# S5's input matrices built by GpSimd in place of VectorE, in a two-layer hybrid trunk on one core

**Trace summary.** One profiled execution on the slowest core, in us unless ns is written; L12 is line 12 of the kernel. 1 busy time (PEld: TensorE's weight loads), 2 busy tenths in 40 slices (PEclk: granted clock), 3 DMA queues, 4 the chain that ended last, 5 costly groups with the idle time before them and its releaser, 6 DMA issues.

```text
span 2582.9 us, 34756 instructions
## 1 busy us (share of the span) xinstructions
PE 2502.1 (97%) x13515; PEld 1987.8 (77%) x13515; DVE 1373.8 (53%) x2559; ACT 1134.7 (44%) x1726; POOL 1326.1 (51%) x818
## 2 busy tenths in 40 slices
PE   8988979999999999999999999999999999999999
PEld 6776757778777877788777887777887788888887
DVE  3789766987952226942421395579787312211112
ACT  5242355676545433324344422466755443322222
POOL 3432345464645664545555632554655457565655
PEclk9999999999999999999999999999999999999999
DMA  6241112232222353223322342222222225233342
GB/s 171 82 150 43 50 50 90 62 95 80 76 64 66 99 164 98 82 82 90 90 76 80 90 135 58 74 74 79 81 78 64 68 66 204 78 106 103 99 121 90
DMA packets 385666, 232.92 MB, mean 90 GB/s; under 512 B 29592, under 2 KB 371552, under 8 KB 383072
## 3 DMA queue, kind: packets, MB, share of 16 engines
q1 hardware_dynamic: 385136, 229.62, 29.9%
q10 hardware_dynamic: 368, 1.08, 0.1%
HBM read 213.88 MB, written 14.69 MB: 88 GB/s over the span
## 4 chain that ended last, share of the span: by engine, by line
PE 84%; DVE 11%; ACT 2%; issue 1%; POOL 1%; DMA 0%; ACTq 0%; SPq 0%; DVEq 0%; POOLq 0%
PE psum L1884 80%; PE psum L2214 2%; DVE scores L1436 2%; DVE top L1434 2%; POOL w_lo L774 1%; DVE xs L1250 0%; DVE scores L1418 0%; DVE search_i L1458 0%; POOL h_lo L782 0%; PE psum L2039 0%; ACT xs L1123 0%; DVE h_lo L1315 0%; PE psum L2318 0%; DVE scratch L1526 0%; POOL ssq L791 0%
## 5 line engine op out<-in xcount | busy, mean ns | idle before, releaser
L774 POOL TENSOR_TENSOR w_lo<-w_raw,w_hi 128x1024 fp32r<-128x1024 f32 (+2 forms) x408 | 905.9, 2221 | 1109.2 <-ACT w_hi L888 1109.0
L1884 PE MATMUL psum<-h_hi,w_hi 128*128 128x512 f32 x1984 | 793.1, 400 | 17.4 <-ACT h_hi L912 7.5
L888 ACT ACTIVATE w_hi<-w_raw 128x1024 fp32r<-128x1024 f32 (+2 forms) x408 | 397.3, 974 | 903.5 <-PE psum L1884 865.1
L1884 PE MATMUL psum<-h_lo,w_hi 128*128 128x512 f32 x1984 | 763.1, 391 | 0.9 <-POOL h_lo L782 0.9
L1884 PE MATMUL psum<-h_hi,w_lo 128*128 128x512 f32 x1984 | 514.6, 390 | 0.0
L1884 PEld LDWEIGHTS psum<-h_hi,w_hi 128*128 128x128 f32 x1984 | 373.4, 188 | 129.6 <-issue 39.5
L1884 PEld LDWEIGHTS psum<-h_lo,w_hi 128*128 128x128 f32 x1984 | 373.5, 188 | 78.3 <-issue 1.9
L1884 PEld LDWEIGHTS psum<-h_hi,w_lo 128*128 128x128 f32 x1984 | 373.5, 188 | 76.6
L1250 DVE TENSOR_TENSOR xs<-xs,psum 128x512 f32<-128x512 f32 x160 | 110.0, 687 | 333.7 <-PE psum L1884 322.8
L1884 PE MATMUL psum<-a_hi,w_hi 128*128 128x512 f32 x704 | 279.5, 397 | 6.5 <-DVE xs L1250 6.5
L1884 PE MATMUL psum<-a_lo,w_hi 128*128 128x512 f32 x704 | 274.6, 390 | 0.0
(11 more groups left out here) (333 smaller groups left out, 3061.6 us busy)
## 6 DMA issues: line engine op xcount, KB each, us to landing
w_raw<-in_w_ffn_in_dram SPq DMA_DIRECT2D x176, 512.0 KB, 3.7
w_raw<-in_w_ffn_out_dram SPq DMA_DIRECT2D x96, 384.0 KB, 3.1
w_raw<-in_w_in_dram SPq DMA_DIRECT2D x68, 512.0 KB, 3.7
w_raw<-in_w_out_dram SPq DMA_DIRECT2D x32, 512.0 KB, 3.6
x_half<-xs SPq DMA_DIRECT2D x8, 1024.0 KB, 6.3
xs<-x_half SPq DMA_DIRECT2D x8, 1024.0 KB, 7.2
w_raw<-in_w_ffn_out_dram SPq DMA_DIRECT2D x32, 256.0 KB, 2.6
out_dram<-mixed SPq DMA_DIRECT2D x8, 512.0 KB, 3.4
```

The costliest lines, as they stand in the source:

```text
L774: eng.tensor_tensor(w_lo(u, n), w_raw[:, u % 3, 0:n], w_hi[:, u % 2, 0:n].bitcast(F32), ALU.subtract).then_inc(sems["weights_ready"], 1)
L888: act(w_hi[:, u % 2, 0:n], w_raw[:, u % 3, 0:n], ACTF.Copy).then_inc(sems["hi_ready"], 1)
L1884: return eng.matmul(out_, lhsT, rhs, start=start, stop=stop, skip_group_check=True)
```

**Old kernel.**

- median of three runs: 2586.95 us
- profiled execution: 2584.79 us, span 2582.9 us
- TensorE busy: 2502.1 us (97%)
- VectorE busy: 1373.8 us (53%)
- ScalarE busy: 1134.7 us (44%)
- GpSimd busy: 1326.1 us (51%)
- chain that ended last: TensorE 84%, VectorE 11%, ScalarE 2%, GpSimd 1%

**Computes.**

```python
def s5_mixer(u, a_re, a_im, log_dt, b_re, b_im, c_re, c_im, d_skip, glu_w, glu_b):
    ...
    mag = jnp.exp(ar * dt)
    ang = ai * dt
    abr, abi = mag * jnp.cos(ang), mag * jnp.sin(ang)
    ...
    bbr = cr[..., None] * br - ci[..., None] * bi
    bbi = cr[..., None] * bi + ci[..., None] * br
    xr = jnp.einsum('blgp,gnp->blgn', uf, bbr)
    xi = jnp.einsum('blgp,gnp->blgn', uf, bbi)
    ...
    _, _, hr, hi = lax.associative_scan(combine, (a_r, a_i, xr, xi), axis=1)
    y = (jnp.einsum('blgn,gpn->blgp', hr, c_re.astype(f32))
         - jnp.einsum('blgn,gpn->blgp', hi, c_im.astype(f32))
         + d_skip.astype(f32)[None, None] * uf)
    y = jax.nn.gelu(y.reshape(bsz, seq, S5_WIDTH))
    y = y * jax.nn.sigmoid(y @ glu_w.astype(f32) + glu_b.astype(f32))

def reference(x, w_in, w_out, ...):
    for l in range(DEPTH):
        h = rmsnorm(x, norm_mix[l])
        proj = h @ w_in[l]
        ...
        mix = jnp.concatenate([y_a, y_b.astype(x.dtype), y_c], axis=-1)
        x = x + mix @ w_out[l]
        h = rmsnorm(x, norm_ffn[l])
        gate, up = jnp.split(h @ w_ffn_in[l], 2, axis=-1)
        x = x + (jax.nn.silu(gate) * up) @ w_ffn_out[l]
    return rmsnorm(x, norm_final)
```

**Change tried.** The four input steps of each layer leave VectorE's queue and enter GpSimd's, at the same places of the plan, except that in layer 0 the fifth step now stands with the sixth, behind S5's steps 4 and 5. GpSimd waits for a new semaphore, `set_made`, before the first. The second half's steps use `prep_tmp` in place of `Xt`, and the first of them waits until every unit counted so far is done. VectorE waits for `z_ready` ahead of the rotations.

```diff
@@ plan @@
                  ret[11:12] + s5[:1] + three[:2], s5[1:2] + ret[12:13] + three[2:4], ret[13:] + s5[2:3] + three[4:5],
-                 s5[3:4] + prep[4:5] + three[5:6], s5[4:6] + prep[5:], s5[6:7] + three[6:8], s5[7:9] + three[8:9],
+                 s5[3:4] + three[5:6], s5[4:6] + prep[4:], s5[6:7] + three[6:8], s5[7:9] + three[8:9],
@@ GpSimd @@
+            def link(ins):
+
+                ins.then_inc(sems["pool_chain"], 1)
+                eng.wait_ge(sems["pool_chain"], st.add("pool_chain"))
+
+            def inputs(l, n):
+
+                g, c = divmod(n, 4)
+                if n == 0:
+                    eng.wait_ge(sems["set_made"], l + 1)
+                    if l == 0:
+                        eng.wait_ge(sems["x1_stored"], 16)
+                if n == 4:
+                    eng.wait_ge(sems["unit_done"], st.now("units"))
+                zs = [P, 8, 4, 16]
+                za, zb = (prep_tmp[:, i, :].rearrange("p (m q e) -> p m q e", m=8, q=4) for i in range(2))
+                of_g = slice(4 * g, 4 * g + 4)
+                pr, pi = (pw[i][:, 0:8, of_g].unsqueeze(3).broadcast_to(zs) for i in range(2))
+                eng.tensor_tensor(za, pr, s5_bb[:, c, of_g, :].unsqueeze(1).broadcast_to(zs), ALU.mult)
+                link(eng.tensor_tensor(zb, pi, s5_bb[:, 1 - c, of_g, :].unsqueeze(1).broadcast_to(zs), ALU.mult))
+                for half in range(2):
+                    rows_ = slice(64 * half, 64 * half + 64)
+                    other = slice(16 * (1 - half), 16 * (1 - half) + 16)
+                    link(eng.memset(Z[g][rows_, c, :, :, other], 0.0))
+                    ins = eng.tensor_tensor(Z[g][rows_, c, :, :, 16 * half:16 * half + 16], za[rows_], zb[rows_],
+                                            ALU.add if c else ALU.subtract)
+                    if half == 0 or c == 0:
+                        link(ins)
+                if c:
+                    ins.then_inc(sems["z_ready"], 1)
+                    eng.wait_ge(sems["z_ready"], st.add("z_ready"))
+
             for step in PLAN:
                 what = step[0]
+                if what in GEMMS and step[3] < GEMMS[what]:
+                    st.add("units")
+                if what == "s5_prep" and step[2] not in (2, 3):
+                    inputs(*step[1:])
@@ VectorE @@
-            def inputs(g, c, place):
...
             def s5_prep(l, n):
 
-                if n == 0 and l == 0:
-                    eng.wait_ge(sems["x1_stored"], 16)
-                if n < 2:
-                    inputs(0, n, prep_tmp)
-                elif n == 2:
+                if n == 2:
+                    eng.wait_ge(sems["z_ready"], st.add("z_ready"))
                     first_rotation()
                     rotations(0, 0, 5, prep_tmp)
                 elif n == 3:
                     rotations(0, 5, 7, prep_tmp)
-                else:
-                    inputs(1, n - 4, Xt)
+                elif n == 5:
+                    st.add("z_ready")
```

More of the change, by code:

```diff
@@ L540, in mask @@
                 return (score[b] if b >= 2 else self.near)[:, first:last]
+        PR, PI = 20, 30
+        pw = [s5p[:, o:o + 9, :] for o in (PR, PI)]
         attention = {(l, h): Attention(l, h) for l in range(DEPTH) for h in range(2)}
@@ L577, in build_trunk @@
                  "out_stored0", "out_stored1", "out_stored2", "act_chain", "dve_chain", "pool_chain",
-                 "round_step", "score_full", "signs_ready", "probe_ready"] + [f"xtok_loaded{t}" for t in range(NB)]
+                 "set_made", "round_step", "score_full", "signs_ready", "probe_ready"] + [f"xtok_loaded{t}" for t in range(NB)]
         sems = {n: ctx.enter_context(nc.semaphore(n)) for n in names}
@@ L1606, in _ @@
             t1, t2, t3, t4, cr, ci, den = sp[11:18]
-            PR, PI = 20, 30
             RR, RI = 40, 48
@@ L1681, in s5_set @@
                     link(tt(s5_t[:, 1, :, :], cib, br, MUL))
-                    link(tt(s5_bb[:, 1, :, :], s5_t[:, 0, :, :], s5_t[:, 1, :, :], ADD))
-            zs, ys = [P, 8, 4, 16], [P, 4, 4, 32]
-            pw = [s5p[:, o:o + 9, :] for o in (PR, PI)]
+                    tt(s5_bb[:, 1, :, :], s5_t[:, 0, :, :], s5_t[:, 1, :, :], ADD).then_inc(sems["set_made"], 1)
+                    eng.wait_ge(sems["set_made"], st.add("set_made"))
+            ys = [P, 4, 4, 32]
             def first_rotation():
@@ L1701, in rotations, with s5_prep @@
                          rr, ri, *t_)
-            def inputs(g, c, place):
[L1705 to L1716, removed]
-                    eng.wait_ge(sems["z_ready"], st.add("z_ready"))
-                else:
-                    link(ins)
-            def s5_prep(l, n):
-                if n == 0 and l == 0:
-                    eng.wait_ge(sems["x1_stored"], 16)
-                if n < 2:
-                    inputs(0, n, prep_tmp)
-                elif n == 2:
+            def s5_prep(l, n):
+                if n == 2:
+                    eng.wait_ge(sems["z_ready"], st.add("z_ready"))
                     first_rotation()
```

**Estimate beforehand.** The prediction took TensorE, busy 97% of the span, to bound the kernel. Its terms, 7 + 12 + 4 + 0.5 - 0.5 = 23 us slower, gave 2610 us, range 2600 to 2623.

**After the run.** Change in run time: +1.0%.

The changed kernel takes 2612.3 us (median of three runs, 2610.88 to 2615.59) against 2586.95 us before: a ratio of 1.0103 with a 95% interval of 1.0089 to 1.0117, some 25 us slower. The prediction was 2610 us, range 2600 to 2623.

What follows compares the result with a forecast made beforehand.

Steps and rivals of the forecast that it cites:

- VectorE's relief: Work of some 4 to 7 us per step leaves VectorE, claimed to give back 1 us at most.
- the cost of an input step on GpSimd: Two products, two fills and two sums of 512 elements a partition: 6.8 us a step, 13.6 us a pair.
- Layer 0's first pair: GpSimd is idle for over 9 us around each step, so the loss is 0 to 1 us.
- Layer 0's second pair: Runs from 238 to 251.6 ahead of low weights that TensorE wants at 247.0; they come at 254: 7 us lost.
- Layer 1's first pair: Both steps queue ahead of the h_lo tiles for the first SwiGLU unit; tiles move 13.6 us, TensorE loses about 12.
- downstream TensorE is dense and gives nothing back: After the delays TensorE has no slack to recover lost time, so the losses stay whole in the sum.
- Layer 1's second pair: First step delays low weights to 1541.8 where TensorE wants them at 1538: 4 us; the other step fits.

**Why the prediction was right in its sum, and where its steps missed.**

**The main cause.** The kernel became 25 us slower because GpSimd works its queue in order, and in three places the new input steps stand ahead of what TensorE needs next: the low halves of the weights (both layers' second pair) and the low parts of the activations (layer 1's first pair). With the second pairs put back on VectorE the kernel took 2597.3 us, 15.0 us less; with layer 1's first pair merely moved some 25 us forward in GpSimd's queue it took 2603.4 us, 8.9 us less; with both, 2586.4 us, the time before, though four of the eight steps were still on GpSimd. Place and work are parted by a run only for layer 1's first pair; for the second pairs the trace alone speaks for the place: the low weights start the moment the steps end, and TensorE waits for them. The prediction named these three places and this mechanism.

**Where the bound is.** It said that TensorE bounds the kernel and that VectorE's relief gives back 1 us at most. The one long wait for VectorE shrank from 6.9 to 5.3 us, but only because TensorE reached it 1.5 us later, at a lower granted clock; the wait ended 0.1 us earlier. The low weights made behind it, at 225, came 0.7 us earlier, and the other 0.6 us of that are a lower clock that lasted less long (0.71 and 0.95 in the two stretches of 10 us from 205, in place of 0.61 and 0.88). With four steps off VectorE and no queue delay the ratio to before was 0.9997. So the step held, with nearly nothing given back: the run of VectorE's work that ends in that wait begins behind a product of TensorE's for the retention, at 170.73 us before and at 170.69 us after; what VectorE won by the input steps that were gone, it waited there (5.4 us in place of 0.7). The Trainium skill, "Perfetto Trace Analysis", section "Optimizing Scalar/DVE Operations", warns that moving operations between VectorE and GpSimd might not help, because they share a read port. The outcome agrees, but by the runs the port is not the main reason: four of the eight steps, on GpSimd, cost nothing where the queue had room.

**A step of the sum: the cost of an input step on GpSimd.** It was put at 6.8 us, 13.6 us a pair, from the 1.35 us of a contiguous subtraction. A step measured 6.0 us undisturbed, a pair 12.0 us: the products with repeated operands take 1.06 us, the sums 1.27 us, the fills 0.52 us. The forecast was too high by 0.8 us a step.

**Layer 0's first pair**, 0 to 1 us forecast: it pushed two sets of low weights back by 8.0 and 1.8 us, which TensorE did not need yet; at 213.8 us the kernel was 0.1 us ahead of the one before. That step held.

**Layer 0's second pair**, 7 us forecast, 7.0 us measured, but not as forecast. The weights were to come at 254 and came at 251.7; TensorE waited 5.4 us, not 7. On top comes a term that the prediction did not have: after the pause the granted clock was 0.66 over 10 us, and the first 12 matmuls took 0.63 in place of 0.39 us. With the pause filled by matmuls whose output nobody reads, the clock stayed at 1.00 and 2.2 us came back. These make 7.6 us, and the 0.7 us won at 225 go off. Two misses, a step too dear and a clock left out, cancelled; that the number fits is luck.

**Layer 1's first pair**, 12 us forecast: TensorE waited 12.0 us in one piece, where it had waited 0.4 us before, but the net loss read from the low weights is 9.7 us; it is 8.9 us by the run that moved the pair, and 10.2 us by the run that left only the first pairs on GpSimd (2597.3 us against 2587.2 us before). The failed step is "downstream TensorE is dense and gives nothing back": two waits for VectorE, of 1.6 and 0.7 us, which the kernel before has 18 and 24 us later, and one of 0.5 us right behind the first tile, were swallowed by the delay, the later ones also because one of VectorE's products took 1.2 us there in place of 3.4. The clock left out acts here too, the other way: it was 0.51 from 1080 to 1090, and the matmuls behind the pause took 0.63 us, which by their start times cost about 1 us. This pause was not filled, so that microsecond is read from one trace and shown by no run.

**Layer 1's second pair**, 4 us forecast: 7.7 us measured, the term that was most mis-sized. Of the difference 2.7 us are the clock (filled, they come back; 0.66 over 10 us without). About 1 us is the first step and the low weights behind it taking 10.0 us in place of the 9.3 forecast: VectorE was doing S5's products of two SBUF operands just then, and the step took 7.3 us where the undisturbed ones take 6.0. The Trainium skill, "SBUF — State Buffer", section "SBUF: two separate sides", says the two engines' shared pair of ports is an exclusive lock held for the whole instruction. The trace agrees in that instructions of both engines stretch there (GpSimd's sum 1.26 to 1.78 us, VectorE's product 0.68 to 1.67 us). That VectorE's products are the reason for the longer step is read from this overlap; no run took them away. Such overlap is not new with the change: before, VectorE's product took 2.88 us there beside GpSimd's low weights.

**The sum.** 7.0, 9.7 and 7.7 us, each read from the shift of the low weights and so net of what VectorE's relief gave, are 24.4 us; the runs say 25.4 us. The profiled execution has a further 1.9 us between 917 and 979 us, where the granted clock stood at 0.83 from 957 to 977 us and at 1.00 in the same stretch before. Nothing of the change acts there: the kernel with layer 1's first pair moved runs the same instructions up to 1040 us, and in its trace the clock is 1.00 from 957 to 977 and the low weights fall back by 0.2 us. In how many executions the dip comes stays open. The forecast of 2610 us lay 2.3 us low, with one term 2.3 us too high, one 3.7 us too low, and a third right by two misses that cancelled; that it came so close is in part luck.

**What to carry to other kernels.**

Before work is moved to an engine that is "half idle", list what stands next in that engine's queue at that very place and when it is needed; idle time counts only between one due date and the next. Here the same two steps cost about 9 us of the kernel's time in one place and nothing a few units earlier. And price a pause of TensorE by its length plus the slow matmuls behind it: here a pause of 5 us cost 2.2 to 2.7 us more.

**What the runs showed of the hardware that was not expected.**

A pause of 5.4 us was enough to bring the granted clock from 250 to 260 us down to 0.66: TensorE ran the first 12 matmuls behind it at 1.2 GHz, the lower of its two clocks. The Trainium skill, "TensorE: Matmul & The Clock Gate", section "Part 1: The HAM clock gate", states that the idle array falls to 1.2 GHz and is back at 2.4 GHz once it has been busy for a while. The traces agree: matmuls of 128x512 took 0.63 us directly behind each pause and 0.39 us some microseconds on, and 44 useless matmuls made the kernel 6.2 us faster than the same kernel without them.

GpSimd's product of two repeated (broadcast) operands of 512 elements a partition took 1.06 us, less than its 1.35 us for a subtraction of contiguous ones that writes fp32r.
